# Order of turns in a two-block transformer kernel: banks, decays, values and the last norm

### Which function is being tuned?

```python
proj = (_rmsnorm(x, norm_w) * (1 + scale) + shift) @ w_in
# state-space branch: y, gated and normed over 1024 channels
y_ssm = _rmsnorm(y * silu(z_ssm), ssm_norm_w)
# attention branch, 8 heads of 128, 8 query blocks of 128, causal, with forget decays
logits = (q @ k.T) * scale + f_cum[q] - f_cum[k]
y_att = (softmax(logits) @ v) * silu(z_att)
merged = g_ssm * (y_ssm @ w_proj_ssm) + g_att * (y_att @ w_proj_att)
x = x + gate * (merged @ w_out)
out = _rmsnorm(x, final_norm_w)
```

### Which lines change?

In `stage_ssd` VectorE adds the squares of most channel tiles one turn later, between the next tile's bank reads and its sum. In `stage_ssm_out` the first gate's two halves go to banks 4 and 5, and no longer take a turn in the rotation of all eight banks. In `stage_attn_c` the first head's decay products (steps 6 and 7) come before the last half of its values (step 5), the maximum waits for the half of the decays that its row of blocks reads, the transposes of the last head's second half of values come ahead of a turn of probabilities and of scores, and ScalarE splits weights behind the values. In `stage_end` the first half's total comes after four of eight k of the last product (before: after five), ScalarE makes the first half's root before the last square, and VectorE makes one normed tile ahead of the last addition of squares.

```diff
--- before.py
+++ after.py
@@ -2330,6 +2330,9 @@
                         add_square(3, hf)
                     for t in range(4 * g, 4 * g + 4) if g else range(3):
                         pair_banks(t)
+                        if t - 1 > 4 * g:
+                            for hf in range(2):
+                                add_square(t - 1, hf)
                         pair_sum(t)
                         if t < 4 * g + 3:
                             weigh_dv(2 * t + 2)
@@ -2337,7 +2340,7 @@
                             gate_dv(t, hf)
                         if t < 4 * g + 3:
                             weigh_dv(2 * t + 3)
-                        for hf in range(2) if t else ():
+                        for hf in range(2) if t == 4 * g + 3 or (g == 0 and t == 2) or t == 4 else ():
                             add_square(t, hf)
                         if t < 4 * g + 2:
                             pair_pick(t + 2)
@@ -2491,7 +2494,8 @@
             def tensor():
                 for n in range(8):
                     for hf in range(2):
-                        bank[GS[n], hf] = lin(GS[n], hf, next_bank(*every), Uh, Ul, need_c, [("gate s", n, hf)])
+
+                        bank[GS[n], hf] = lin(GS[n], hf, next_bank(*every) if n else 4 + hf, Uh, Ul, need_c, [("gate s", n, hf)])
                         if n == 0:
                             bank["S", hf] = next_bank(*every)
                             total("S", hf, bank["S", hf], RA, ("acc", "S", 7, hf))
@@ -2589,6 +2593,8 @@
         def stage_attn_c():
             FZ, FQ, FK, FV, GA = BLK["fz"], BLK["fq"], BLK["fk"], BLK["fv"], BLK["ga"]
             NF = 64
+
+            FIRST = (0, 1, 2, 3, 4, 6, 7, 5)
             parts = [(FQ, 0), (FQ, 1), (FK, 0), (FK, 1), (FV, 0), (FV, 1), None, None]
             for e, others in ((dv, ("pe", "ac", "po")), (ac, ("pe", "dv", "po")), (po, ("pe", "dv", "ac")), (sp, ALL)):
                 after(e, "end ssm", of=others)
@@ -2607,16 +2613,18 @@
                 for n in range(8):
                     for hf in range(2):
                         bank[FZ[n], hf] = lin(FZ[n], hf, next_bank(0, 1, 2, 3), Uh, Ul, need_c, [("z", "C", n, hf)])
-                for s in range(8):
+                for s in FIRST:
                     head(0, s, next_bank(4, 5, 6, 7))
                 for i in range(NF + 4):
                     if i >= 5 and i % 2:
                         values((i - 5) // 2)
+                    if i == NF - 4:
+                        turn_v(i // 8, 1)
                     if 3 <= i < NF + 3:
                         turn_p(i - 3)
                     if i < NF:
                         scores(i)
-                    if i < NF and i % 8 in (3, 4):
+                    if i < NF - 4 and i % 8 in (3, 4):
                         turn_v(i // 8, i % 8 - 3)
                     if head_step(i):
                         head(*head_step(i), (7, 1, 7, 3, 7, 5, 7, 7)[i % 8])
@@ -2718,17 +2726,17 @@
                         on.wait_ge(ac, "c shift", i - 1)
                         ac.activation(S[:, 0:nk], S[:, 0:nk], ACT.Exp, bias=fm[:, c0 + 1:c0 + 2], accum_out=fm[:, c0 + 2:c0 + 3]) \
                             .then_inc(*on.up(ac, "c exp", i - 1))
-                    if i and head_step(i - 1) and (i - 1) % 8 in (1, 3, 5):
-
-                        w_hi(parts[(i - 1) % 8][0][(i - 1) // 8 + 1] + 2)
-                    if i in (NF - 6, NF - 4):
-                        w_hi(GA[(i - NF + 6) // 2] + 2)
                     if i < NF and i % 8 in (3, 4):
                         h, c = i // 8, i % 8 - 3
                         on.wait_ge(ac, "c vT", h, c)
                         if h:
                             on.wait_ge(ac, "c out", 4 * h - 1)
                         ac.activation(Vfh[:, 4 * c:4 * c + 4, :], ps[:, 5, :].rearrange("p (a m) -> p a m", a=4), ACT.Copy).then_inc(*on.up(ac, "c v_hi", h, c))
+                    if i and head_step(i - 1) and (i - 1) % 8 in (1, 3, 5):
+
+                        w_hi(parts[(i - 1) % 8][0][(i - 1) // 8 + 1] + 2)
+                    if i in (NF - 6, NF - 4):
+                        w_hi(GA[(i - NF + 6) // 2] + 2)
                     if head_step(i):
                         head_ac(*head_step(i))
                     if NF - 8 <= i < NF - 4:
@@ -2801,7 +2809,7 @@
                         nk, S, c0, w = width(i), Pf[i % 3], 4 * (i % 4), i % 2
                         o = ps[:, 2 * w:2 * w + 2, :].rearrange("p a n -> p (a n)")[:, 0:nk]
                         on.wait_ge(dv, "c scores", i)
-                        on.wait_ge(dv, "fb", h, 1)
+                        on.wait_ge(dv, "fb", h, i % 8 // 4)
                         if i >= 3:
                             on.wait_ge(dv, "c pT", i - 3)
                         dv.tensor_tensor_reduce(S[:, 0:nk], o, FB[h % 2][:, 0:nk], 1.0, 3.0 * NEG, ALU.add, ALU.max, fm[:, c0:c0 + 1]) \
@@ -3001,8 +3009,13 @@
             def tensor():
                 for n in range(8):
                     for hf in range(2):
-                        mid = (lambda: first_total(0)) if (n, hf) == (7, 1) else None
-                        bank[CO[n], hf] = lin(CO[n], hf, next_bank(0, 1, 2, 3), Uh, Ul, need_m, [("res", n, hf)], mid)
+                        b = bank[CO[n], hf] = next_bank(0, 1, 2, 3)
+                        if (n, hf) == (7, 1):
+                            lin(CO[n], hf, b, Uh, Ul, need_m, [], None, 0, 4)
+                            first_total(0)
+                            lin(CO[n], hf, b, Uh, Ul, need_m, [("res", n, hf)], None, 4)
+                        else:
+                            lin(CO[n], hf, b, Uh, Ul, need_m, [("res", n, hf)])
                 first_total(1)
 
             def first_total(hf):
@@ -3017,6 +3030,8 @@
                         on.wait_ge(dv, "mm", CO[n], hf)
                         on.wait_ge(dv, f"x{n}", "E")
                         dv.scalar_tensor_tensor(y, ps[:, bank[CO[n], hf], :], ada[:, 16 + n:17 + n], y, ALU.mult, ALU.add).then_inc(*on.up(dv, "res", n, hf))
+                        if (n, hf) == (7, 1):
+                            normed_out(0, 0)
                         if n:
                             on.wait_ge(dv, "sq", "E", n, hf)
                             if n > 1:
@@ -3024,9 +3039,13 @@
                             dv.tensor_tensor(RA[:, half(hf)], RA[:, half(hf)], T_sq[n, hf][0], ALU.add).then_inc(*on.up(dv, "acc", "E", n, hf))
                 for hf in range(2):
                     for k in range(8):
-                        y = hT[:, k, half(hf)]
-                        on.wait_ge(dv, "rstd", "E", hf)
-                        dv.scalar_tensor_tensor(y, y, v("fnw2", k), RA[:, half(hf)], ALU.mult, ALU.mult).then_inc(*on.up(dv, "last", k, hf))
+                        if (k, hf) != (0, 0):
+                            normed_out(k, hf)
+
+            def normed_out(k, hf):
+                y = hT[:, k, half(hf)]
+                on.wait_ge(dv, "rstd", "E", hf)
+                dv.scalar_tensor_tensor(y, y, v("fnw2", k), RA[:, half(hf)], ALU.mult, ALU.mult).then_inc(*on.up(dv, "last", k, hf))
 
             def scalar():
                 after(ac, "end merge", of=("pe", "dv", "po"))
@@ -3040,9 +3059,8 @@
                             to, before = T_sq[n, hf]
                             on.wait_ge(ac, *before)
                         ac.activation(to, hT[:, n, half(hf)], ACT.Square).then_inc(*on.up(ac, "sq", "E", n, hf))
-                    if n == 7:
-                        rstd("E", 0, 4, RA, T)
-                rstd("E", 1, 5, RA, T)
+                        if n == 7:
+                            rstd("E", hf, 4 + hf, RA, T)
 
             def gpsimd():
                 for i in CO:
```

### What did one profiled run look like?

The page is one execution under the profiler, slowest core; times in us unless marked ns, Lnnn a source line. Parts: engine busy times, 40 slices in busy tenths (PEclk is TensorE's granted clock), DMA queues, the critical chain, the costliest instruction groups (busy, mean ns, idle before and its releaser), DMA issues.

```text
span 2860.4 us, 36415 instructions
## 1 busy us (share of the span) xinstructions
PE 2767.9 (97%) x13800; PEld 2270.9 (79%) x13800; DVE 1548.4 (54%) x2720; ACT 1353.4 (47%) x2485; POOL 876.8 (31%) x714
## 2 busy tenths in 40 slices
PE   8999989999999999999998999999999999999997
PEld 6778867777788888887775777778787888887885
DVE  6667775643288888887567865532002444433034
ACT  5658863435267677674345334541113333333122
POOL 0334441223356555562121222123221111112321
PEclk9999999999999999999999999999999999999998
DMA  3111132221100000013111210132211010001232
GB/s 133 35 36 41 34 119 72 90 81 37 38 13 10 10 10 10 10 30 116 69 53 43 103 30 23 30 100 81 66 49 37 30 30 30 30 30 45 81 118 74
DMA packets 54444, 148.78 MB, mean 52 GB/s; under 512 B 6144, under 2 KB 14976, under 8 KB 54272
## 3 DMA queue, kind: packets, MB, share of 16 engines
q1 hardware_dynamic: 54272, 146.46, 15.6%
HBM read 129.66 MB, written 16.78 MB: 51 GB/s over the span
## 4 chain that ended last, share of the span: by engine, by line
PE 89%; DVE 4%; ACT 4%; POOL 2%; issue 2%; DMA 0%; POOLq 0%; ACTq 0%; DVEq 0%
PE ps L327 83%; PE ps L445 4%; PE ps L2671 1%; PE ps L768 1%; ACT t L311 1%; ACT t L807 0%; POOL t L1308 0%; POOL t L1312 0%; DVE t L898 0%; POOL t L1750 0%; DVE t L3029 0%; DVE t L867 0%; DVE t L2308 0%; DVE t L1877 0%; ACT L807 0%
## 5 line engine op out<-in xcount | busy, mean ns | idle before, releaser
L327 PE MATMUL ps<-t,t 128*128 128x512 f32 (+5 forms) x11912 | 2610.0, 378 | 67.2 <-DVE t L636 9.0
L327 PEld LDWEIGHTS ps<-t,t 128*128 128x128 f32 (+2 forms) x11912 | 2070.1, 185 | 536.1 <-issue 83.8
L318 POOL TENSOR_TENSOR t<-t,t 128x1024 fp32r<-128x1024 f32 (+2 forms) x169 | 365.5, 2163 | 1253.5 <-ACT t L311 890.6
L311 ACT ACTIVATE t<-t 128x1024 fp32r<-128x1024 f32 (+2 forms) x205 | 186.9, 912 | 531.1 <-PE ps L327 530.7
L1692 DVE TENSOR_TENSOR t<-ps,t 128x512 fp32r<-128x512 f32 x256 | 164.4, 683 | 33.1 <-ACT t L1603 31.6
L1750 POOL TENSOR_SCALAR t<-t,t 128x1024 f32<-128x1024 f32 x128 | 143.6, 1123 | 119.2 <-DVE t L1698 114.1
L445 PE MATMUL ps<-t,t 128*128 128x128 f32 x1176 | 157.4, 274 | 10.8 <-POOL t L1750 7.6
L445 PEld LDWEIGHTS ps<-t,t 128*128 128x128 f32 x1176 | 132.7, 141 | 29.8 <-issue 15.4
L1705 DVE TENSOR_REDUCE t<-ps 128x1 f32<-128x1024 f32 x128 | 154.1, 1204 | 1.8 <-PE ps L327 1.8
L1611 ACT ACTIVATE t<-ps,t 128x1024 f32<-128x1024 f32 x128 | 142.9, 1116 | 2.4 <-DVE t L1705 2.2
L1603 ACT ACTIVATE t<-ps 128x512 fp32r<-128x512 f32 x256 | 139.0, 591 | 9.3 <-PE ps L445 5.5
(11 more groups left out here) (221 smaller groups left out, 2398.5 us busy)
## 6 DMA issues: line engine op xcount, KB each, us to landing
t<-in_wflat SPq DMA_DIRECT2D x156, 512.0 KB, 3.6
t<-in_wada SPq DMA_DIRECT2D x48, 256.0 KB, 4.7
t<-in_xT SPq DMA_DIRECT2D x16, 512.0 KB, 7.3
t<-in_wflat SPq DMA_DIRECT2D x32, 128.0 KB, 2.0
hd<-t SPq DMA_DIRECT2D x8, 512.0 KB, 3.1
t<-hd SPq DMA_DIRECT2D x8, 512.0 KB, 7.6
x2d<-t SPq DMA_DIRECT2D x8, 512.0 KB, 6.8
md<-t SPq DMA_DIRECT2D x16, 256.0 KB, 4.4
```

Of the source, the lines that this page charges most:

```text
L311: ac.activation(parts(i)[0][:, 0:n], raw[i % 2][:, 0:n], ACT.Copy).then_inc(*on.up(ac, "whi", i))
L318: e.tensor_tensor(lo[:, 0:n], raw[i % 2][:, 0:n], hi[:, 0:n], ALU.subtract) \
L327: return pe.matmul(o, l, r, start=start, stop=stop)
```

### How fast was the old version?

| | |
|---|---|
| median of 3 runs | 2861.99 us (2859.33 to 2864.09) |
| profiled execution | 2861.72 us |
| its span | 2860.4 us |
| PE busy | 2767.9 us (97%) |
| PEld busy | 2270.9 us (79%) |
| DVE busy | 1548.4 us (54%) |
| ACT busy | 1353.4 us (47%) |
| POOL busy | 876.8 us (31%) |

### Faster or slower?

| | before | after |
|---|---|---|
| median | 2860.48 us (2859.17 to 2864.09, 6 runs) | 2852.88 us (2849.67 to 2853.63, 6 runs) |
| profiled execution | 2861.72 us | 2852.4 us |
| its span | 2860.4 us | 2851.1 us |

A forecast was written before the change was run, and what follows sets the result against it. TensorE, working 97% of the span, was taken to set the time. Gains of 1.3 + 0.9 + 1.6 + 0 + 3.9 = 7.7 us, rounded down a little for the merge stage's shifted banks, gave 2854.6 us, range 2851.6 to 2857.8.

The forecast's parts named there:

- The first gate: State-space output: banks 4 and 5 start the gate 2.9 us earlier, 1.5 us of wait comes back: 1.3 us gained.
- The sign of the squares: At the first gate: moved squares put about 0.6 us in front of the total's last addends.
- The shifted rotation: Start of the attention stage: banks shifted by two, first product no longer meets the bank evicted last: 0.9 us gained.
- The first head's decays: Attention, next head's first product: of its 2.0 us wait, one partly hidden 0.6 us eviction is left: 1.6 us gained.
- The last head's values: Attention, 2.2 us wait: transposes come earlier, but scores later and VectorE does maximum and probabilities first: 0 us gained.
- The end: Last stage: first half's root comes under the last product, VectorE's norm products start earlier: about 3.9 us gained.
- The feared case: Late root holds the last square, mid-kernel gains pass to the next wait: 2862 us; chance 0.26 within 0.2%, 0.02 slower.

### Why the prediction had the direction and the time, but too small a gain and a wrong gate step

The forecast was 2854.6 us, 7.4 us below the 2861.99 us measured before. Measured were 2852.88 us, inside the range given (2851.6 to 2857.8), and a gain of 0.33% (0.23 to 0.44%), 9.4 us. In the traces the changed stretch is 10.1 us shorter, where the sum was 7.7. Nearly all of the 2.4 us between them belongs to one step, the first gate; that the time still fell inside the range is owed to the width of the range, not to that step.

**Main cause.** Two things of nearly equal size make the gain. At the end, VectorE's sixteen norm products follow 4.0 us sooner (from the read of the last product to VectorE's end 12.1 instead of 16.1 us; with the last stage changed alone also 12.1). In the state-space stage, up to the read of its last output, 3.6 us go, all of it by moving additions of squares behind bank reads: with these moved alone the stretch was 3.61 us shorter and the kernel took 0.9985 of its time. Of the 3.6 us, 2.2 are TensorE's clock in the one trace of the kernel before; in two other traces with the same wait the clock cost 1.5 us, and against them the stage gains 2.9 us. The rest is 1.6 us behind the first head of the attention, 1.1 us of a shifted bank rotation, less 0.2 us at the last head.

**The first gate (forecast 1.3 us, measured 3.6): the step that failed.** It had two errors.

- *The sign of the squares.* The forecast had them delay the first total of squares: last addends ready 0.6 us later, a new wait of 1.5 us, and the gain credited to banks 4 and 5. But before, two additions stood in VectorE's queue ahead of the last tile's bank reads, so they held the bank that the gate wanted. They could begin only at 1854.89 us, when ScalarE's square was there, and took 2.55 us: the first began inside a split of weights by GpSimd and took 1.95 us instead of 0.69. Moved behind the reads the two take 1.28 us, and the reads begin 2.9 us earlier (counted from the start of the stage's second group). The additions at the end begin 1.4 us earlier (68.7 instead of 70.1 us from that start), and the total does not wait at all. With free banks alone TensorE's 2.9 us wait also went, but the total then waited 0.9 us; on top of the moved squares the banks add nothing in this stage (248.75 against 248.74 us). The wait that does come back, 1.3 us, is for the second gate's weights, which ScalarE splits only behind the logarithm and exponential of the root. The forecast had a returned wait of about the right size in the wrong place, and a wrong reason for it.
- *The clock, missing from the sum.* Behind the 2.9 us wait the granted clock was 0.50, the 1.2 GHz level, for 4.7 us. With twelve spare matmuls put into that wait and the gate starting when it did, the clock stayed at 1.00 and the stage was 2.2 us shorter. The wait was worth its own 2.9 us and 2.2 us of clock, less the 1.3 us that came back: 3.8 us by this sum, 3.6 measured. The Trainium skill (TensorE: Matmul & The Clock Gate, Part 1) says that the clock gate follows how busy the array has recently been, half rate when idle and full rate when busy; the filler agrees with that.

The granted clock in short windows around each wait shows this; in the 40 slices of the profile's page it does not show.

**The shifted rotation (forecast 0.9 us, measured 1.1).** The first attention product no longer meets the bank evicted last. With the first gate's banks changed alone this stretch was 1.10 us shorter, 0.9 of it that wait; where the other 0.2 us come from is not shown. No wait appeared in the merge stage.

**The first head's decays (forecast 1.6 us, measured 1.6).** The next product's bank now holds values, freed by one eviction of 0.6 us instead of by eight small activations of 2.16 us together: TensorE's wait went from 2.0 to 0.4 us, in the kernel after and with the attention stage changed alone.

**The last head's values (forecast 0, measured 0.2 us longer).** The transposes came earlier, but the scores later by as much, and VectorE does the maximum and the probabilities ahead of the values' low part. Timeline of the kernel after, 2560 to 2584 us:

```profile
2568.78 0.60 PE L445 MATMUL ps<-t,t 128*128 128x128 f32 x4
...
2569.35 1.33 PE L327 MATMUL ps<-t,t 128*128 128x512 f32 x7
...
2570.72 0.82 DVE L2815 CUSTOM_DVE_ANT_0 t<-ps,t 128x640 f32<-128x640 f32 x1 [0.25 <-PE ps L327]
...
2572.25 0.69 DVE L2828 TENSOR_TENSOR t<-ps,t 128x512 fp32r<-128x512 f32 x1
2573.08 0.88 PE L327 MATMUL ps<-t,t 128*128 128x256 f32 x6 [2.40 <-DVE t L2828]
```

VectorE stands 0.25 us for the later scores, and everything behind shifts with it.

**The end (forecast 3.9 us, measured 4.0).** The first half's root is ready 0.17 us before VectorE reads the last product, as estimated (under the last product): logarithm, one table load of 1.28 us and exponential take 2.6 us together and lie beside the last matmuls. One norm product fills the gap while ScalarE squares, fifteen follow without a stop.

**The feared case** was that a late root would hold the last square and that the gains in mid-kernel would be handed on to the next wait. The root was in time by 0.17 us; and with everything but the end changed the stretch up to the last product was 6.2 us shorter, so little was handed on: 1.3 us to the wait for weights, and 0.2 us at the last head.

### What carries over to other kernels?

Price a wait of TensorE at its length plus what the granted clock does in the windows behind it, and subtract the next wait in line, which can be that of another engine's queue (here the weights, 1.3 us). When a bank comes free late, look at what stands ahead of the read in the reader's own in-order queue before choosing another bank: here two additions, each 0.7 us long by itself, began late and ran long there, held TensorE for 2.9 us, and moving them gave the gate stage's whole gain. At a kernel's end, count what the last engine must still do, and start it on the half that is ready under the last matmuls.

### What did the runs show of the hardware that was not expected?

VectorE's additions of squares ran longer where GpSimd was splitting weights. Of the 14 additions of squares in the state-space stage of the kernel before, nine took about 0.69 us and five took 1.95 us. The five are those that began inside a split, as the one at 1854.89 us did in the split from 1853.93 to 1856.29 us. In the kernel after two of the 14 are as long, again those that began inside a split. In the last stage an addition that began inside a split took 2.46 us (2820.31 us, split from 2819.83 to 2822.22), its neighbours 0.69. No run moved the split alone, so that GpSimd is the cause is read from the traces and not shown by an experiment. Of the 2.9 us by which the gate's bank came late, 1.3 us lie in this one addition.

The same wait does not always lower the clock. The 2.9 us wait at the first gate was followed by a low clock in all three traces that had it, but not alike: 0.50 for 4.7 us before (2.2 us lost), and for a shorter time with the end changed alone:

```profile
1856.20:1859.10 2.90, 0.00 (x1) 1.00 0.45 181
1859.10:1861.00 1.90, 1.86 (x5) 0.54 0.00 0
1861.00:1863.00 2.00, 2.00 (x7) 0.58 0.00 0
```

That is 1.5 us lost against the kernel with the filler. The 2.0 us wait behind the first head was followed by a low clock in one trace of five, and the 2.2 to 2.4 us wait at the last head in three of eight. A shorter wait is not safe either. At about 1770 us, in the state-space stage ahead of all the stretches above, TensorE waits 1.1 us in every kernel; in five of the eight traces the clock fell to 0.50 behind it, and from there to TensorE's next resume, at about 1793 us, it took 24.0 instead of 22.5 us. Behind the waits of 0.4 to 1.5 us at the gates, at the start of the attention stage and behind the first head it did not fall in any. With the squares alone, windows at the last head:

```profile
2571.40:2573.60 2.20, 0.00 (x0) 1.00 0.00 0
2573.60:2578.00 4.40, 4.39 (x23) 0.68 0.39 115
```

Each such fall cost one execution 0.6 to 2.2 us, as much as a part of this change is worth, and some of the scatter of the runs should come from it; that share was not measured. The Trainium skill (TensorE: Matmul & The Clock Gate, Part 1) calls the number of matmuls at the low rate at a kernel's start run-variable. In the middle of this kernel the traces show the like: 1.5 and 2.2 us were lost behind the same 2.9 us wait.

A switch of ScalarE's function cost one table load here: the logarithm at 2833.79 takes 0.69 us, the load starts at 2834.50 and takes 1.28, and the exponential starts at 2835.79. The Trainium skill (ScalarE: Activation LUTs, What ACT_TABLE_LOAD costs) gives about 1.28 us for the load, which agrees, and about 2.66 us with a drain for each switch. Between these two instructions the trace has 1.31 us in all; by an estimate with the page's 2.66 us the root would have been ready 1.35 us later, behind the read of the last product, where it was ready 0.17 us ahead of it.
